# Query-times-decay products on GpSimd instead of VectorE, and GpSimd's late weight loads in the common order

## Chip, cores and metric

The kernel runs on 8 cores of one Trainium2 chip. The time is in device microseconds (us), that of the slowest core from the start of the program to its end; lower is better. A core has five engines with a queue of instructions each: TensorE (PE in the profile, its weight loads PEld), VectorE (DVE), ScalarE (ACT), GpSimd (POOL) and SyncE (SP). An engine takes its instructions strictly in order, and a wait on a semaphore holds everything behind it.

## What is computed

One layer of a diffusion backbone, for 32 context requests of 256 tokens and 4 latent requests of 1024, model width 1024. Cut to what matters here (retention and its surroundings):

```python
h = rmsnorm(x, norm1) * (1 + scale1) + shift1
q, k, v, g, hu, g_ret, g_hy = split(h @ w_in)
# retention, 4 heads, chunks of 128 tokens, forward; backward is the same on the flipped sequence
att = einsum('bhid,bhjd->bhij', qc, kc) * dmat
o = (einsum('bhij,bhjv->bhiv', att, vc)
     + einsum('bhid,bhdv->bhiv', qc, s) * q_decay[None, :, :, None])
s = s * chunk_decay + einsum('bhjd,bhjv->bhdv', kc * k_decay, vc)
# after both directions
y_ret = (silu(g) * head_groupnorm(o_f + o_b)) @ w_ret_o
y_hy = hyena(hu) @ w_hy_o
mix = sigmoid(g_ret) * y_ret + sigmoid(g_hy) * y_hy
x = x + gate1 * (mix @ w_out)
x = x + gate2 * ((silu(a) * b) @ w_ffn_out)      # a, b = split(modulated rmsnorm(x) @ w_ffn_in)
```

## The kernel before

Each core has 1536 tokens, in three sets of 512: "a", "b" (a latent sequence, or context requests) and "c" (two context requests). The features lie on the 128 partitions, so a matrix product of 1024 features for 128 outputs is eight matmuls of 128x512 that gather in one bank of PSUM. There are eight banks; from the projections on, the wide products take turns in the lower four, the retention in the upper four, and a product can start only when the engine that reads the bank's former content is done with it.

All engines walk through one list, ORDER, which `stage_order` writes. Its entries are stages such as `("q", "c", 1)`; each engine has a function for the stages that concern it and skips the others. `spread(dense, side)` lays a side list evenly between the entries of a dense one, and a `("pause",)` only takes up a place. So the list sets the order on TensorE, ScalarE and VectorE, and on GpSimd as far as GpSimd follows it.

The stages around the change, in their order:

- the projections of a and b, with the chain of states between them (`turn`, `kdec`, `kv`). SyncE writes eight new states to memory (nsf, nsb) as they come;
- the projections q and sg of set c, with the output of set a between them (`output_order("a")`). For each chunk of 128 tokens: `att` on TensorE makes the scores (L752), and `att` on VectorE multiplies them with the decay table into ATT (L1416), then the queries with the forward and the backward decays into QF and QB (L1421, L1422; for set c one product, L1419). `o` on TensorE (L766, L771, L772) is ATT x V, QF x forward state and QB x backward state. Then come `bn_stats` and `bn_aggr` on VectorE, `rstd` for a pair of chunks on ScalarE (L1081, L1083; it needs another function table, so an ACT_TABLE_LOAD stands ahead), `nmr` on VectorE, `on` on ScalarE (four small instructions of L1092 a chunk), and `got` on TensorE, a transpose (L780);
- the gates and the merge of set a (`gate` L791, `y` L807, which needs the weights w_ho), with the output of set b between them; then w_out (L818); the same for b with the output of c; for c alone; and the feed-forward layers of a, b and c (L837, L848).

QF and QB have two buffers each, so the products of chunk c overwrite those of chunk c - 2, and wait for its `o`; the first two of a set wait for the last two of the set before.

GpSimd does arithmetic in the first third (L1578, L1585, L1612 and others) and issues most weight loads (each one takes its queue some 0.9 us). It follows ORDER up to the first half of the gate weights, `("load", "gates", 0)`, in the middle of the projections. The later loads are written out behind its loop, with waits of their own: second half of the gate weights (L1624, L1625) once all eight new states have been written to memory, whose buffers it takes, then w_ho (L1671), w_o (L1673) once q of c is done, then the feed-forward weights (L1679, L1704):

```python
for i in range(2):
    pool.wait_ge(L_nf[i].sem, L_nf[i][3])
pool.wait_ge(P.sem, P["ada", 19])
half_gates(1)
pool.wait_ge(P.sem, P["v", "c", 3])
pool.dma_start(out=WHO, ...)
pool.wait_ge(P.sem, P["q", "c", 3])
pool.dma_start(out=WO, ...)
```

Of the kernel before, what the change touches and what calls it, by code (L numbers as in the profile page):

```python
# [16 lines left out]
DFF = 2816  # L17
# [108 lines left out]
def stage_order():  # L126
# [75 lines left out]
    def proj(name, t):  # L202
        return [(name, t, i) for i in range(4)]
# [6 lines left out]
    o += spread(proj("q", "c") + proj("sg", "c"), output_order("a"))  # L210
# [11 lines left out]
    o += wout("b")  # L222
    o += spread(merge("c"), norm2("b"), upto=9) + wout("c")
# [6 lines left out]
    o += spread(ffn1("a"), norm2("c"), upto=9) + ffn2("a")  # L230
# [14 lines left out]
def lay_out(known):  # L245
# [187 lines left out]
    def tensor_program(pe):  # L433
# [321 lines left out]
        def o_(t, c):  # L755
            ps = B.take("o", t, c, ring=HIGH)
            pe.wait_ge(*B.free("o", t, c))
            pe.wait_ge(V.sem, V["attm", t, c])
            if t == "c":
                pe.wait_ge(A.sem, A["cslot", c // 2, "b" if c % 2 == 0 else "f"])  # L760
            else:
                pe.wait_ge(A.sem, A["slot", "f", 7])
                pe.wait_ge(A.sem, A["slot", "b", 7])
            for h in range(4):
                out = ps[:, h * 128:(h + 1) * 128]
                pe.matmul(out, lhsT=ATT[c % 2][:, h, :], rhs=VT[t][:, c, h * 128:(h + 1) * 128], start=True, stop=False)  # L766
                if t == "c":
                    ins = pe.matmul(out, lhsT=QF[c % 2][:, h, :], rhs=SLC[c][:, h, :], start=False, stop=True)
                else:
                    i = c if t == "a" else 7 - c  # L770
                    pe.matmul(out, lhsT=QF[c % 2][:, h, :], rhs=SLF[i][:, h, :], start=False, stop=False)  # L771
                    ins = pe.matmul(out, lhsT=QB[c % 2][:, h, :], rhs=SLBK[7 - i][:, h, :], start=False, stop=True)  # L772
            ins.then_inc(P.sem, 1); P("o", t, c)
# [364 lines left out]
    def vector_program(v):  # L1138
# [268 lines left out]
        def att(t, c):  # L1407
            csl = slice(c * 128, (c + 1) * 128)
# [130 lines left out]
    def gpsimd_program(pool):  # L1539
# [86 lines left out]

        def load(what, i=None):
# [33 lines left out]
        stages = dict(sums=sums, sq=sq, diag=diag, halo=halo, halo_c=halo_c, edge=edge, inv2=inv2, tables=tables, load=load)  # L1661
# [3 lines left out]

        for i in range(2):
            pool.wait_ge(L_nf[i].sem, L_nf[i][3])
        pool.wait_ge(P.sem, P["ada", 19])
        half_gates(1)
        pool.wait_ge(P.sem, P["v", "c", 3])  # L1670
        pool.dma_start(out=WHO, in_=who_d.rearrange("(k p) n -> p k n", p=128)).then_inc(L_who.sem, 16); L_who("all")  # L1671
        pool.wait_ge(P.sem, P["q", "c", 3])
        pool.dma_start(out=WO, in_=wo_d.rearrange("(k p) n -> p k n", p=128)).then_inc(L_wo.sem, 16); L_wo("all")  # L1673


        def ffn_in(half, cb):
            w = 512 if cb < 5 else 256
            dst = (F1B if half else F1A)[cb]
            pool.dma_start(out=dst, in_=weights(wf1_d, half * DFF + cb * 512, w)).then_inc(L_f1[half][cb].sem, 16); L_f1[half][cb]("all")  # L1679

        pool.wait_ge(V.sem, V["got", "c", 3])
        ffn_in(0, 0)
        for i in range(4):
            pool.wait_ge(L_ns[i].sem, L_ns[i]["all"])
        ffn_in(1, 0)
        ffn_in(0, 1)
        ffn_in(1, 1)
        ffn_in(0, 5)
        ffn_in(1, 5)
        pool.wait_ge(P.sem, P["y", "b", 7, 1])  # L1690
        ffn_in(0, 2)
        pool.wait_ge(P.sem, P["y", "c", 7, 1])
        ffn_in(1, 2)
        ffn_in(0, 3)
        ffn_in(1, 3)
        ffn_in(0, 4)
        ffn_in(1, 4)
        row = 0
        for i, (off, n) in enumerate(F2U):
            if i == 3:  # L1700
                pool.wait_ge(P.sem, P["wo", "c", 7])
            if i == 4:
                pool.wait_ge(A.sem, A["h2", "c", 7])
            pool.dma_start(out=bf(off, n, 1024), in_=wf2_d[row * 128:(row + n) * 128, :].rearrange("(k p) n -> p k n", p=128)).then_inc(L_f2.sem, 16)  # L1704
            L_f2("all" if i == 4 else i)
            row += n
# [306 lines left out]
```

## Time and profile before

| what | value |
|---|---|
| time before, median of 3 runs | 999.73 us (997.18 to 1012.05) |
| the profiled execution's own time | 997.72 us |
| its span on the slowest core, core 1, to which all rows belong | 996.0 us |
| spans of the 8 cores | 982.4 to 996.0 us |
| mean granted TensorE clock of the 8 cores | 0.961 to 0.968 of full speed |

The span goes from the first to the last instruction; 1.7 us of the execution's time lie around it. In the rows, "idle before <-releaser" is how long the engine stood still ahead of an instruction, and what ended it. The granted clock is a share of 2.4 GHz: 1.00 in a stretch is 2.4 GHz all through, 0.50 is 1.2 GHz all through.

### The profile page before, as it was taken

How to read it: one execution, taken by the hardware profiler on the slowest of the kernel's cores; microseconds unless marked ns; L12 is line 12 of the kernel's file. 1: busy time of each engine (PE TensorE's matmuls, PEld its weight loads, DVE VectorE, ACT ScalarE, POOL GpSimd, SP SyncE). 2: the span in 40 equal slices, each digit the busy share in tenths (PEclk: the TensorE clock that was granted, in tenths of full speed). 3: DMA queues.
4: the chain of work that ended last, by engine and by line, in shares of the span. 5: the costliest groups of instructions: out<-in, count | busy, mean ns of one | idle time of the engine just before them, and what ended most of it. 6: DMA issues, size and time to landing. Idle time of an engine off the chain costs nothing.

```text
span 996.0 us, 14588 instructions; the slowest of 8 cores (982.4 to 996.0 us)
## 1 busy us (share of the span) xinstructions
PE 902.8 (91%) x4750; PEld 423.1 (42%) x4750; DVE 461.2 (46%) x868; ACT 373.2 (37%) x644; POOL 156.6 (16%) x262
## 2 busy tenths in 40 slices
PE   3486999999968899979987999999999999999994
PEld 1133344544533455445433444444444444444442
DVE  4778535455325816746557654531122222323224
ACT  1645455553752336456246453431113111131111
POOL 4245463322426010100000100200000000000000
PEclk9987799999999999999989999999999999999998
DMA  9991511307869692392313099999220002100022
GB/s 167 203 177 27 171 64 43 117 1 85 101 81 131 97 123 43 88 162 48 128 63 107 14 201 194 196 158 162 53 60 1 32 32 71 36 12 32 32 84 95
DMA packets 76913, 91.98 MB, mean 92 GB/s; under 512 B 3016, under 2 KB 54920, under 8 KB 76586
## 3 DMA queue, kind: packets, MB, share of 16 engines
q0 software_dynamic: 50032, 45.88, 33.8%
q1 hardware_dynamic: 26810, 45.18, 14.4%
q8 instruction: 41, 0.67, 0.3%
q14 instruction: 30, 0.25, 0.1%
HBM read 121.19 MB, written 15.73 MB: 137 GB/s over the span
## 4 chain that ended last, share of the span: by engine, by line
PE 79%; DVE 9%; DMA 5%; issue 3%; ACT 3%; POOL 0%; DVEq 0%; SPq 0%; ACTq 0%; POOLq 0%
PE ps L837 23%; PE ps L848 11%; PE ps L791 7%; PE ps L531 6%; PE ps L678 5%; PE ps L818 4%; PE ps L500 3%; PE ps L807 3%; PE ps L600 3%; DMA arena<-w_ho 2%; PE ps L671 2%; PE ps L615 1%; PE ps L513 1%; DMA arena<-w_ada 1%; PE ps L628 1%
## 5 line engine op out<-in xcount | busy, mean ns | idle before, releaser
L837 PE MATMUL ps<-arena 128*128 128x512 bf16 x1056 | 228.9, 379 | 0.0
L837 PEld LDWEIGHTS ps<-arena 128*128 128x128 bf16 x1056 | 103.3, 98 | 125.7 <-issue 1.7
L1505 DVE TENSOR_TENSOR arena<-ps,arena 128x512 bf16<-128x512 f32 x66 | 45.6, 692 | 165.0 <-PE ps L837 165.0
L848 PE MATMUL ps<-arena 128*128 128x512 bf16 x528 | 114.4, 379 | 0.0
L1122 ACT ACTIVATE arena<-ps 128x512 f32<-128x512 f32 x66 | 39.3, 595 | 146.8 <-PE ps L837 146.5
L791 PE MATMUL ps<-arena 128*128 128x512 bf16 x384 | 92.1, 396 | 2.2 <-ACT arena L1104 2.2
L1111 ACT ACTIVATE arena<-arena 128x512 f32<-128x512 f32 x48 | 30.2, 630 | 142.7 <-DVE arena L1481 123.7
L1481 DVE SCALAR_TENSOR_TENSOR arena<-ps,sm,arena 128x512 f32<-128x512 f32 x48 | 36.0, 751 | 98.6 <-PE ps L848 82.5
L848 PEld LDWEIGHTS ps<-arena 128*128 128x128 bf16 x528 | 51.7, 98 | 62.2
L678 PE MATMUL ps<-arena 128*128 128x512 bf16 x288 | 68.4, 385 | 1.6 <-DVE arena L1313 1.6
L531 PE MATMUL ps<-arena 128*128 128x512 bf16 x288 | 68.1, 388 | 1.7 <-DVE sm L1201 1.7
L791 PEld LDWEIGHTS ps<-arena 128*128 128x128 bf16 x384 | 38.3, 101 | 49.6 <-issue 10.1
L1454 DVE SCALAR_TENSOR_TENSOR arena<-arena,ps 128x512 f32<-128x512 f32 x48 | 32.0, 684 | 39.3 <-PE ps L807 30.8
L807 PE MATMUL ps<-arena 128*128 128x512 bf16 x192 | 45.4, 379 | 0.8 <-DMA arena<-w_ho 0.8
L1104 ACT ACTIVATE arena<-ps 128x512 f32<-128x512 f32 x48 | 28.0, 594 | 43.3 <-PE ps L791 36.3
L531 PEld LDWEIGHTS ps<-arena 128*128 128x128 bf16 x288 | 28.2, 100 | 34.9 <-issue 5.4
L818 PE MATMUL ps<-arena 128*128 128x512 bf16 x192 | 42.2, 379 | 0.5 <-DVE arena L1461 0.5
L1679 POOL DMA_DIRECT2D arena<-w_f x12 | 10.5, 902 | 193.0 <-DVE arena L1481 143.6
L678 PEld LDWEIGHTS ps<-arena 128*128 128x128 bf16 x288 | 27.4, 99 | 31.1 <-issue 4.0
L984 ACT ACTIVATE arena<-ps,sm 128x512 bf16<-128x512 f32 x36 | 25.8, 745 | 26.6 <-PE ps L556 20.3
L1051 ACT CAST arena<-ps 128x512 bf16<-128x512 f32 x36 | 20.9, 585 | 39.5 <-PE ps L678 27.6
L500 PE MATMUL ps<-arena 128*128 128x512 bf16 x136 | 34.4, 394 | 0.7 <-DVE sm L1191 0.7
(224 smaller groups left out, 1251.0 us busy)
## 6 DMA issues: line engine op xcount, KB each, us to landing
arena<-w_in POOLq DMA_DIRECT2D x11, 1024.0 KB, 19.7
arena<-w_f POOLq DMA_DIRECT2D x10, 1024.0 KB, 32.2
arena<-w_ada POOLq DMA_DIRECT2D x16, 512.0 KB, 9.8
arena<-xT SPq DMA_DIRECT2D x3, 2048.0 KB, 19.6
arena<-xT SPq DMA_DIRECT2D x24, 256.0 KB, 5.2
x1s<-arena SPq DMA_DIRECT2D x24, 256.0 KB, 7.3
arena<-x1s SPq DMA_DIRECT2D x24, 256.0 KB, 2.7
yT<-arena SPq DMA_DIRECT2D x24, 256.0 KB, 2.0
```

The source lines that it names most:

```text
L500: ins = pe.matmul(ps, lhsT=tab[:, q, n, :], rhs=EO[o][2 * i + q // 2], start=n == 0, stop=n == nT - 1 and q != 0)
L531: ins = pe.matmul(ps, lhsT=WHU[:, k, ch * 128:(ch + 1) * 128], rhs=HT[t][:, k, :], start=k == 0, stop=k == 7)
L678: ins = pe.matmul(ps, lhsT=w[:, k, h * 128:(h + 1) * 128], rhs=HT[t][:, k, :], start=k == 0, stop=k == 7)
L791: ins = pe.matmul(ps, lhsT=w[oc // 4][:, k, oc % 4 * 128:(oc % 4 + 1) * 128], rhs=HT[t][:, k, :], start=k == 0, stop=k == 7)
L807: ins = pe.matmul(ps, lhsT=w[:, k, oc * 128:(oc + 1) * 128], rhs=src[:, k, :], start=k == 0, stop=k == 3)
L818: ins = pe.matmul(ps, lhsT=WO[:, k, oc * 128:(oc + 1) * 128], rhs=MIXT[:, k, :], start=k == 0, stop=k == 7)
L837: ins = pe.matmul(ps, lhsT=w[cb][:, k, c:c + 128], rhs=HT[t][:, k, :], start=k == 0, stop=k == 7)
L848: ins = pe.matmul(ps, lhsT=WF2[k][:, oc * 128:(oc + 1) * 128], rhs=UT[:, k, :], start=k == 0, stop=k == 21)
L1122: act.activation(out=SA[ch % 2], in_=B["fa", t, ch], func=AF.Silu).then_inc(A.sem, 1); A("fa", t, ch)
L1454: v.scalar_tensor_tensor(out=tg, in0=tg, scalar=1.0, in1=B["y", t, oc, i], op0=ALU.add, op1=ALU.mult).then_inc(V.sem, 1); V("m", t, oc, i)
L1481: v.scalar_tensor_tensor(out=out, in0=B[stage, t, oc], scalar=g, in1=old, op0=ALU.mult, op1=ALU.add).then_inc(V.sem, 1); V(what, t, oc)
L1505: v.tensor_tensor(out=UT[:, ch, :], in0=B["fb", t, ch], in1=SA[ch % 2], op=ALU.mult).then_inc(V.sem, 1); V("ut", t, ch)
```

## The change

Two things change. The products QF and QB leave VectorE and become a stage `att` of GpSimd, in the same chunks and into the same buffers, QB ahead of QF; TensorE's `o` now waits for VectorE's ATT and for GpSimd's QF. And since GpSimd has to make them in the order of the list, the loads that were written out behind its loop become entries of the list, with the same waits.

```diff
-    o += spread(proj("q", "c") + proj("sg", "c"), output_order("a"))
+    o += [("load", "gates", 1)] + spread(proj("q", "c") + [("load", "wo")] + proj("sg", "c"), output_order("a"))
...
-    o += wout("b")
-    o += spread(merge("c"), norm2("b"), upto=9) + wout("c")
+    o += [("load", "ffn", 0)] + wout("b")
+    o += spread(merge("c"), norm2("b"), upto=9) + [("load", "ffn", 1)] + wout("c") + [("load", "ffn_out", i) for i in range(4)]
...
-    o += spread(ffn1("a"), norm2("c"), upto=9) + ffn2("a")
+    o += spread(ffn1("a"), norm2("c") + [("load", "ffn_out", 4)], upto=10) + ffn2("a")
...
-            pe.wait_ge(V.sem, V["attm", t, c])
+            pe.wait_ge(V.sem, V["att", t, c])
+            pe.wait_ge(G.sem, G["qf", t, c])
...
             v.tensor_tensor(out=ATT[c % 2], in0=heads(B["att", t, c]), in1=DM[back], op=ALU.mult).then_inc(V.sem, 1); V("att", t, c)
             B.emptied("dve", "att", t, c)
-            if t == "c":
-                v.tensor_tensor(out=QF[c % 2], in0=QT[t][:, :, csl], in1=QDFR if back else QDB, op=ALU.mult).then_inc(V.sem, 1); V("attm", t, c)
-            else:
-                v.tensor_tensor(out=QF[c % 2], in0=QT[t][:, :, csl], in1=QDF if t == "a" else QDFR, op=ALU.mult).then_inc(V.sem, 1); V("qf", t, c)
-                v.tensor_tensor(out=QB[c % 2], in0=QT[t][:, :, csl], in1=QDB if t == "a" else QDBR, op=ALU.mult).then_inc(V.sem, 1); V("attm", t, c)
...
+        def att(t, c):
+            csl = slice(c * 128, (c + 1) * 128)
+            back = t == "b" or (t == "c" and c % 2)
+            before = (t, c - 2) if c >= 2 else ((AFTER[t], 2 + c) if t != "a" else None)
+            if before:
+                pool.wait_ge(P.sem, P["o", *before])
+            if c == 0:
+                pool.wait_ge(A.sem, A["q", t, 3])
+            if t == "c":
+                pool.tensor_tensor(out=QF[c % 2], in0=QT[t][:, :, csl], in1=QDFR if back else QDB, op=ALU.mult).then_inc(G.sem, 1); G("qf", t, c)
+            else:
+                pool.tensor_tensor(out=QB[c % 2], in0=QT[t][:, :, csl], in1=QDB if t == "a" else QDBR, op=ALU.mult).then_inc(G.sem, 1); G("qb", t, c)
+                pool.tensor_tensor(out=QF[c % 2], in0=QT[t][:, :, csl], in1=QDF if t == "a" else QDFR, op=ALU.mult).then_inc(G.sem, 1); G("qf", t, c)
```

GpSimd's queue before, from the second half of the gate weights on (L1624, L1625 gate weights, L1671 w_ho, L1673 w_o, L1679 the first feed-forward weights):

```order
L1624 DMA arena<-w_in 128x8x512 [waits d_nf0,d_nf1,pe_done]
L1625 DMA arena<-w_in 128x8x512
L1671 DMA arena<-w_ho 128x4x1024 [waits pe_done]
L1673 DMA arena<-w_o 128x8x1024 [waits pe_done]
L1679 DMA arena<-w_f 128x8x512 [waits dve_done]
L1679 DMA arena<-w_f 128x8x512 [waits d_ns0,d_ns1,d_ns2,d_ns3]
L1679 DMA arena<-w_f 128x8x512 x2
L1679 DMA arena<-w_f 128x8x256 x2
```

And now (L1619, L1620 gate weights, L1660 w_ho, L1698 QB, L1699 QF, L1663 w_o; behind this piece come the eight products of set b and the four of set c, then the feed-forward weights):

```order
L1619 DMA arena<-w_in 128x8x512 [waits d_nf0,d_nf1,pe_done]
L1620 DMA arena<-w_in 128x8x512
L1660 DMA arena<-w_ho 128x4x1024 [waits pe_done]
L1698 TENSOR_TENSOR arena<-arena 128x512 [waits act_done]
L1699 TENSOR_TENSOR arena<-arena 128x512
L1698 TENSOR_TENSOR arena<-arena 128x512
L1699 TENSOR_TENSOR arena<-arena 128x512
L1698 TENSOR_TENSOR arena<-arena 128x512 [waits pe_done]
L1699 TENSOR_TENSOR arena<-arena 128x512
L1698 TENSOR_TENSOR arena<-arena 128x512 [waits pe_done]
L1699 TENSOR_TENSOR arena<-arena 128x512
L1663 DMA arena<-w_o 128x8x1024 [waits pe_done]
```

The products of set a stand behind the gate weights and w_ho, and w_o behind set a's last product.

TensorE, from the projection behind `o` of chunks 0 and 1 of set a on, before (L678 a projection of set c, L752 scores, L780 the transpose, L766 and L771 the start of `o` of chunk 2):

```order
L752 MATMUL ps<-arena 128x128 [waits dve_done]
L752 MATMUL ps<-arena 128x128 x3
L678 MATMUL ps<-arena 128x512 [waits act_done]
L678 MATMUL ps<-arena 128x512 x7
L752 MATMUL ps<-arena 128x128 [waits dve_done]
L752 MATMUL ps<-arena 128x128 x3
L780 MATMUL ps<-arena 128x128 [waits act_done]
L780 MATMUL ps<-arena 128x128 x3
L678 MATMUL ps<-arena 128x512 [waits act_done]
L678 MATMUL ps<-arena 128x512 x7
L766 MATMUL ps<-arena 128x128 [waits act_done,dve_done]
L771 MATMUL ps<-arena 128x128
```

And now (L781 is the transpose, L767, L772 and L773 are `o`):

```order
L752 MATMUL ps<-arena 128x128 [waits dve_done]
L752 MATMUL ps<-arena 128x128 x3
L678 MATMUL ps<-arena 128x512 [waits act_done]
L678 MATMUL ps<-arena 128x512 x7
L752 MATMUL ps<-arena 128x128 [waits dve_done]
L752 MATMUL ps<-arena 128x128 x3
L781 MATMUL ps<-arena 128x128 [waits act_done]
L781 MATMUL ps<-arena 128x128 x3
L767 MATMUL ps<-arena 128x128 [waits act_done,dve_done,pool_done]
L772 MATMUL ps<-arena 128x128
L773 MATMUL ps<-arena 128x128
```

The load of w_o takes a place among the dense entries, so the side stages behind it are spread anew: `o` of chunk 2 comes right behind the transpose of chunk 0, and the first sg projection behind it.

ScalarE around the first `rstd` of set a, before (L1051 copies of the q projections of set c, L1081 and L1083 `rstd`, L1092 `on`):

```order
L1051 CAST arena<-ps 128x512 [waits pe_done] x3
L866 ACT_TABLE_LOAD
L1081 ACTIVATE sm<-sm 128x8 [waits dve_done]
L1083 ACTIVATE sm<-sm 128x8 [waits act_done]
L1051 CAST arena<-ps 128x512 [waits pe_done]
L1092 ACTIVATE arena<-ps,sm 128x128 [waits dve_done]
L1092 ACTIVATE arena<-ps,sm 128x128 x7
L1051 CAST arena<-ps 128x512 [waits pe_done]
```

And now (L1052 the copies, L1082 and L1084 `rstd`, L1093 `on`):

```order
L1052 CAST arena<-ps 128x512 [waits pe_done] x4
L867 ACT_TABLE_LOAD
L1082 ACTIVATE sm<-sm 128x8 [waits dve_done]
L1084 ACTIVATE sm<-sm 128x8 [waits act_done]
L1093 ACTIVATE arena<-ps,sm 128x128 [waits dve_done]
L1093 ACTIVATE arena<-ps,sm 128x128 x3
L1052 CAST arena<-ps 128x512 [waits pe_done]
L1093 ACTIVATE arena<-ps,sm 128x128 x4
```

The first `rstd`, with the table load ahead of it, stands one copy later than before, and a copy stands between `on` of chunk 0 and of chunk 1.

## Rows read from the trace of the kernel before

**Rows 1.** The page's first part: busy us, share of the span, instructions.

```profile
PE 902.8 (91%) x4750; PEld 423.1 (42%) x4750; DVE 461.2 (46%) x868; ACT 373.2 (37%) x644; POOL 156.6 (16%) x262
```

**Rows 2.** Timeline at 417 us: start, length, engine, line, [idle before, releaser].

```profile
417.05 0.42 DVE L1422 TENSOR_TENSOR arena<-arena 128x512 bf16<-128x512 bf16 x1
...
417.82 0.22 PE L766 MATMUL ps<-arena 128*128 128x128 bf16 x1 [1.65 <-DVE arena L1422]
...
419.13 0.22 PE L766 MATMUL ps<-arena 128*128 128x128 bf16 x1 [0.47 <-DVE sm L1433]
...
419.73 0.88 POOL L1624 DMA_DIRECT2D arena<-w_in  x1 [58.19 <-DMA nsb<-arena]
...
421.47 0.78 POOL L1671 DMA_DIRECT2D arena<-w_ho  x1
```

**Rows 3.** GpSimd's arithmetic, one row a line: count, then ns min/median/max.

```profile
L1612 POOL TENSOR_TENSOR arena<-arena x8: 1147/1156/1603, 307.8 to 322.5; 128x512 bf16<-128x512 f32 x8
...
L1578 POOL TENSOR_TENSOR arena<-arena x16: 1028/1038/1482, 27.9 to 79.8; 128x512 f32<-128x512 f32 x16
...
L1585 POOL TENSOR_SCALAR arena<-arena,sm x36: 592/610/1044, 81.3 to 199.4; 128x128 bf16<-128x128 bf16 x36
...
L1593 POOL TENSOR_SCALAR arena<-arena,sm x24: 306/312/315, 112.5 to 215.8; 128x4 bf16<-128x4 bf16 x24
```

**Rows 4.** VectorE's forward products of L1421, the same view.

```profile
L1421 DVE TENSOR_TENSOR arena<-arena x8: 414/416/417, 416.7 to 458.0; 128x512 bf16<-128x512 bf16 x8
```

**Rows 5.** Timeline at 319 to 325 us, GpSimd and VectorE (columns as in rows 2).

```profile
319.20 4.95 POOL L1612 TENSOR_TENSOR arena<-arena 128x512 bf16<-128x512 f32 x4 [4.29 <-DVE arena L1310]
...
323.05 1.64 DVE L1274 TENSOR_TENSOR arena<-arena 128x1024 bf16<-128x1024 bf16 x1
...
324.80 0.69 DVE L1276 TENSOR_TENSOR arena<-arena 128x1024 bf16<-128x1024 bf16 x1
```

**Rows 6.** Timeline of TensorE, 419 to 452 us (columns as in rows 2).

```profile
419.79 1.89 PE L678 MATMUL ps<-arena 128*128 128x512 bf16 x8
...
428.11 5.34 PE L678 MATMUL ps<-arena 128*128 128x512 bf16 x24
...
436.06 0.38 PE L780 MATMUL ps<-arena 128*128 128x128 bf16 x4 [2.60 <-ACT arena L1092]
...
437.45 0.38 PE L780 MATMUL ps<-arena 128*128 128x128 bf16 x4 [1.01 <-ACT arena L1092]
...
437.79 5.28 PE L791 MATMUL ps<-arena 128*128 128x512 bf16 x16
...
444.27 1.89 PE L807 MATMUL ps<-arena 128*128 128x512 bf16 x8 [0.75 <-DMA arena<-w_ho]
...
446.66 3.62 PE L791 MATMUL ps<-arena 128*128 128x512 bf16 x16
```

**Rows 7.** Timeline of ScalarE, 421 to 428 us (columns as in rows 2).

```profile
421.71 0.30 ACT L1081 ACTIVATE sm<-sm 128x8 f32<-128x8 f32 x1 [3.55 <-DVE sm L1436]
...
422.21 0.57 ACT L1051 CAST arena<-ps 128x512 bf16<-128x512 f32 x1
422.68 2.91 ACT L1092 ACTIVATE arena<-ps,sm 128x128 bf16<-128x128 f32 x8
...
426.79 1.28 ACT L866 ACT_TABLE_LOAD   x1 [0.73 <-PE ps L678]
```

**Rows 8.** Stretches of TensorE: us, busy (instructions), granted clock, DMA share, GB/s.

```profile
98.00:105.00 7.00, 6.26 (x18) 0.50 0.93 300
436.00:440.00 4.00, 2.93 (x14) 0.72 1.08 177
```

**Rows 9.** Timeline of the last group's chunks, 531 to 545 us (columns as in rows 2).

```profile
531.80 0.41 DVE L1419 TENSOR_TENSOR arena<-arena 128x512 bf16<-128x512 bf16 x1
...
532.47 0.22 PE L766 MATMUL ps<-arena 128*128 128x128 bf16 x1 [1.23 <-DVE arena L1419]
...
544.38 0.58 PE L780 MATMUL ps<-arena 128*128 128x128 bf16 x4 [3.50 <-ACT arena L1092]
```

More of the change, by code:

```diff
@@ L1407, in att @@
         def att(t, c):
-            csl = slice(c * 128, (c + 1) * 128)
             back = t == "b" or (t == "c" and c % 2)
@@ L1625, in half_gates, with ffn_in @@
             pool.dma_start(out=WGH[i], in_=weights(win_d, 4608 + i * 512, 512)).then_inc(L_gh[i].sem, 16); L_gh[i]("all")
+        def ffn_in(half, cb):
+            w = 512 if cb < 5 else 256
+            dst = (F1B if half else F1A)[cb]
+            pool.dma_start(out=dst, in_=weights(wf1_d, half * DFF + cb * 512, w)).then_inc(L_f1[half][cb].sem, 16); L_f1[half][cb]("all")
         def load(what, i=None):
@@ L1650, in load @@
                 pool.dma_start(out=WRO, in_=wro_d.rearrange("(k p) n -> p k n", p=128)).then_inc(L_wro.sem, 16); L_wro("all")
-            elif what == "gates":
+            elif what == "gates" and i == 0:
                 pool.wait_ge(P.sem, P["cinv2", 1, 1])
                 half_gates(0)
+            elif what == "gates":
+                for x in range(2):
+                    pool.wait_ge(L_nf[x].sem, L_nf[x][3])
+                pool.wait_ge(P.sem, P["ada", 19])
+                half_gates(1)
+                pool.wait_ge(P.sem, P["v", "c", 3])
+                pool.dma_start(out=WHO, in_=who_d.rearrange("(k p) n -> p k n", p=128)).then_inc(L_who.sem, 16); L_who("all")
+            elif what == "wo":
+                pool.wait_ge(P.sem, P["q", "c", 3])
+                pool.dma_start(out=WO, in_=wo_d.rearrange("(k p) n -> p k n", p=128)).then_inc(L_wo.sem, 16); L_wo("all")
+            elif what == "ffn" and i == 0:
+                pool.wait_ge(V.sem, V["got", "c", 3])
+                ffn_in(0, 0)
+                for x in range(4):
+                    pool.wait_ge(L_ns[x].sem, L_ns[x]["all"])
+                for half, cb in ((1, 0), (0, 1), (1, 1), (0, 5), (1, 5)):
+                    ffn_in(half, cb)
+                pool.wait_ge(P.sem, P["y", "b", 7, 1])
+                ffn_in(0, 2)
+            elif what == "ffn":
+                pool.wait_ge(P.sem, P["y", "c", 7, 1])
+                for half, cb in ((1, 2), (0, 3), (1, 3), (0, 4), (1, 4)):
+                    ffn_in(half, cb)
+            elif what == "ffn_out":
+                if i == 3:
+                    pool.wait_ge(P.sem, P["wo", "c", 7])
+                if i == 4:
+                    pool.wait_ge(A.sem, A["h2", "c", 7])
+                off, n = F2U[i]
+                row = sum(m for _, m in F2U[:i])
+                pool.dma_start(out=bf(off, n, 1024), in_=wf2_d[row * 128:(row + n) * 128, :].rearrange("(k p) n -> p k n", p=128)).then_inc(L_f2.sem, 16)
+                L_f2("all" if i == 4 else i)
@@ L1660, in gpsimd_program @@
         pool.wait_ge(L_hyb.sem, L_hyb["all"])
-        stages = dict(sums=sums, sq=sq, diag=diag, halo=halo, halo_c=halo_c, edge=edge, inv2=inv2, tables=tables, load=load)
+        stages = dict(sums=sums, sq=sq, diag=diag, halo=halo, halo_c=halo_c, edge=edge, inv2=inv2, tables=tables, load=load, att=att)
         for stage, *args in ORDER:
@@ L1664, in gpsimd_program @@
                 stages[stage](*args)
[L1666 to L1706, printed above, removed]
     def sync_program(sp):
```

## The prediction

> **What bounds the kernel now.** I read the page's busy shares first: TensorE is busy for 902.8 of 996.0 us, 91%, VectorE for 46%, GpSimd for 16% [rows 1]. So a microsecond is won only where TensorE stands idle or runs slow, and every microsecond that TensorE is made to wait is lost, unless a wait further on takes it up. Then I read TensorE's timeline, looking only at rows with an idle time in brackets, around the places where the change acts. For set a there are six: `o` of chunk 0 waits 1.65 us for the last product on VectorE (the row of L1422 ends at 417.47, `o` starts at 417.82, so the handover takes 0.35); `o` of chunk 1 waits 0.47 for a bank [rows 2]; two waits of 2.60 and 1.01 for `on`, and 0.75 for the load of w_ho [rows 6]; and one more that is no wait: the sixteen matmuls of the first gate take 5.28 us, the sixteen a little later 3.62 [rows 6]. In the stretch of the slow ones the granted clock is 0.72 [rows 8], between its levels 1.0 (2.4 GHz) and 0.5 (1.2 GHz), and TensorE had been nearly idle for 4 us before. That costs 5.28 - 3.62 = 1.66 us. For set b I found no idle row in front of `o`. For set c, `o` waits 1.23 for VectorE, and the transpose 3.50 for `on` [rows 9]. Last I looked at GpSimd's queue, since work goes there: the issue of the second half of the gate weights stands still until 419.73, until the last new state has landed in memory (its releaser is the DMA of nsb), and w_ho is issued at 421.47 [rows 2]. TensorE's `o` of set a began at 417.82, before either of them.
>
> **What goes.** 20 products leave VectorE: two for each chunk of a and b (16), one for each of c (4), at 0.416 us each [rows 4], 8.3 us in all. Nearly all lies beside TensorE's work. Set a's are dealt with below. Set b's go unnoticed, as TensorE does not wait there. In set c VectorE has a backlog ahead of `on`: three of the four products of about 0.33 us net (they start sooner after one another than they last; by the row of L1419, 0.41, it is 1.2 us in all) stand before it. I take 1.0 us off the 3.50, with 0 and 1.4 as its bounds: nothing if ScalarE's own work is late, 1.4 if each counts with its full length and a little of the wait goes with it.
>
> **What a product costs on GpSimd.** The trace of before has no product of two bf16 tiles there. The nearest row is L1612, 128x512, one bf16 and one f32 in, bf16 out: median 1.156, back to back 1.14. From below, L1578 with both inputs the same f32 tile: 1.038. From above, the bf16 row L1585: 0.610 for 128 columns against 0.312 for 4 in L1593, which is 2.4 ns a column, and 0.312 + 508 x 0.0024 = 1.53 for 512 [rows 3]. I take 1.14, as L1612 is a product of two tiles of this size.
>
> The Trainium skill ("GPSIMD Engine Reference", Engine selection) puts a two-input operation on GpSimd at about twice VectorE's time. Here rows 3 and 4 say 1.156 against 0.416, 2.8 times; by the page's factor four products would be an estimated 3.3 us, and the sum below 1.2 us smaller.
>
> **Where it stands in the queue.** This is the step that decides. The list has the gate weights and w_ho ahead of set a's products, so GpSimd, which had nothing to do, cannot start them before it is through with a wait for memory. w_ho is issued at 421.47 + 0.78 = 422.25. Two products: 424.5. With the handover of 0.35, `o` of chunk 0 starts at 424.85 instead of 417.82: +7.0. The next two products end at 426.8, `o` of chunk 1 starts at 427.15 instead of 419.13: +8.0. TensorE has nothing else meanwhile: the next projection stands behind both in its queue, and after it the rest of the program.
>
> **The slow clock behind it.** TensorE idles from 416.2 to 424.85. After 4 us of near idleness the next sixteen wide matmuls cost 1.66 us more [rows 6, 8]; so I give the next eight, q of chunk 2, 1.89 + 1.66 = 3.55.
>
> **The chain from there to the first gate.** `o` of chunk 1 is followed by q after 0.66 (419.79 - 419.13) [rows 2, 6], so q runs from 427.8 to 431.35. On ScalarE `rstd` now stands behind the copy of that q: copy 0.57, table load 1.28 [rows 7], 433.2. From the start of `rstd` to that of `on` it was 422.68 - 421.71 = 0.97: 434.2. `on` of a chunk is half of 2.91: 435.65. The copy of the next q lies between: 436.2. `on` of chunk 1: 437.7. `o` of chunk 2 needs the bank that this frees and has no projection ahead of it any more: 438.05. Its 0.66, an sg projection of 1.89, a transpose of 0.35 and `o` of chunk 3 of 0.66 bring TensorE to 441.6 for the next sg projections, which began at 428.11: +13.5. At the end a little comes back, as the second `rstd` now stands ahead of a silu copy: sg (PE done 440.6), table 1.28 and silu 0.6, table 1.28: `rstd` at 443.8; 0.55 for it, table 1.28, two silus of 0.6 and 2.91 for two `on`: 449.75; the last transpose at 449.95 instead of 437.45, +12.5.
>
> **The sum.** From +12.5 I take the slow clock of the first gate, 1.66 (TensorE idles for only 2.4 us in two pieces before it now), and the 0.75 for w_ho, which lands at 444.2 as before and is needed at about 454; then the 1.0 of set c. 12.5 - 1.66 - 0.75 - 1.0 = +9.1. The load of w_o moves behind the products, to about 434; its use is behind the eight gates and merges of set a, and each gate alone is 3.62 us of TensorE: nothing. The feed-forward loads keep their place behind GpSimd's last product and their waits: nothing. Sets b's and c's products stand in GpSimd's queue with nothing ahead of them but their own wait for `o` two chunks back; two take 2.3 us and dense work of several us lies between: nothing, as long as that cover stands; without it up to 2.3 a pair. On the profiled execution's own 997.72 us this gives 1006.8; on the median of 999.73, 2.0 above it, 1008.8. I predict 1007.
>
> The bounds: a product at 1.04 to 1.53 moves the +8.0 by -0.4 to +1.6. The clock costs nothing or 1.66 after the long wait, and comes back before the gate or doesn't: -1.66 to +1.66. Set c -0.4 to +1.0. Together 9.1 - 2.5 = +6.6 to 9.1 + 4.3 = +13.4, 1004.3 to 1011.1 on the profile's base, 1013 on the median's.
>
> **A rule that speaks against the change.** At 319 us four products of GpSimd take 4.95 instead of 4 x 1.14 = 4.6, and the VectorE product of L1274, which starts at 323.05, takes 1.64, where L1276 of the same shape takes 0.69 once GpSimd is through [rows 5]. So the two engines can slow each other. The same skill page (Specifications) says that they share an SBUF interface, with contention when a VectorE instruction has two SBUF inputs. By that rule nothing is added in set a, where VectorE's work beside the products reads PSUM; by the bare row one of the four products could take 1.6, +0.45. It is within the range either way.
>
> **Rivals.** *Swallowed:* the waits that stand there anyway (2.60, 1.01, 0.75) and the slow first gate (1.66), 6.0 in all, take up most of the +8.0, because `on` follows sooner than I reckon; 8.0 - 6.0 - 1.0 = +1.0, 998.7. For it: those waits are real rows. Against: they hang on the same `rstd`, which hangs on `o` of chunk 1. 0.12. *Faster:* GpSimd gets to set a's products in time, since the states land before `o` is due. Then set a gains 1.65 + 0.47, set c 1.0 to 4.7, and the clock up to 1.66 more: 992. It decides when w_ho is issued before about 414, and the row has it at 421.47. 0.04. *Slower by over 2%:* the clock stays at 1.2 GHz through the starved stretch until the gates are done. It did for 7 us at 98 us, with TensorE busy for 6.26 of them [rows 8]. There are 64 wide matmuls until then, 14.5 us at full clock (64 x 3.62 / 16); all at half makes +14.5 - 1.66 more, +22, 1019.7. It takes a new wait of 4 us every few us. 0.06. *The change doesn't move the queue* (GpSimd's order is as before): the listing of its queue says otherwise.
>
> **Chances.** My case 0.78 (with its own range 1004 to 1013), swallowed 0.12, faster 0.04, slower 0.06. The range reaches from 1000, which takes in the swallowed case on the median's base (1000.7), up to 1015, 2 us above the upper bound. About 2% is what a measurement of this kernel can tell from no change, that is 20 us. Faster by more: 0.01; slower by more: 0.07; within: 0.92.
>
> **What would show it.** Right: GpSimd's first product starts at the end of the w_ho issue, 2.5 us behind the last state's landing; `o` of chunk 0 waits for POOL for some 8.5 us; products of 1.1 to 1.2; the gap to before is 7 us at `o`, 12 at the last transpose, 10 at the first `y`, 9 from set c on; VectorE's busy time 8 us smaller, GpSimd's 23 larger; no other wait for POOL. Wrong: `o` of set a released by VectorE, a product at 1.5 and more, waits for POOL in sets b or c, or a gap that closes behind set a.

## The result, and the profile after

| | before | after |
|---|---|---|
| median of the runs | 999.73 us | 1010.64 us |
| ratio, 95% interval | | 1.0123 [1.0114, 1.0132] |
| spans of the 8 cores in the profiled execution | 982.4 to 996.0 us | 1003.5 to 1013.0 us |
| mean granted clock of the 8 cores | 0.961 to 0.968 | 0.953 to 0.960 |

The ratio leaves disturbed executions out, so it is not the quotient of the two medians. It makes some 12.3 us; 1007 was predicted, with 1000 to 1015 as the range. The rows of before belong to core 1, which ended last there; now core 0 does. I read core 1 again, so that like stands beside like: 996.0 became 1009.2, +13.2.

The page's first part for the slowest core, which answers to [rows 1]:

```profile
PE 910.4 (90%) x4750; PEld 426.3 (42%) x4750; DVE 456.4 (45%) x848; ACT 373.5 (37%) x644; POOL 180.0 (18%) x282
```

GpSimd has its 20 products and 23.4 us more, VectorE 20 instructions fewer and only 4.8 us less. TensorE makes the same 4750 matmuls and is busy for 7.6 us more (5.4 on core 1, 908.2 against 902.8): part of the loss is no waiting, but slower work.

GpSimd's timeline on core 1, which answers to the last two of [rows 2] (start, length, engine, line, [idle before, releaser]; L1619 is the first of two loads of the late gate weights, L1660 is w_ho, L1698 and L1699 are the products QB and QF, L1663 is w_o):

```profile
418.58 0.88 POOL L1619 DMA_DIRECT2D arena<-w_in  x1 [57.74 <-DMA nsb<-arena]
...
420.32 0.78 POOL L1660 DMA_DIRECT2D arena<-w_ho  x1
421.08 1.19 POOL L1698 TENSOR_TENSOR arena<-arena 128x512 bf16<-128x512 bf16 x1
422.20 1.18 POOL L1699 TENSOR_TENSOR arena<-arena 128x512 bf16<-128x512 bf16 x1
...
433.16 0.95 POOL L1663 DMA_DIRECT2D arena<-w_o  x1 [3.17 <-PE ps L752]
```

The queue stands still for 57.74 us, until the last state is in memory, issues three loads, and only then makes the first product. The eight products of set a follow one another every 1.11 us. The grouping by line for QF, with who waited for it:

```profile
L1699 POOL TENSOR_TENSOR arena<-arena x8: 1142/1152/1600, 422.2 to 464.4; 128x512 bf16<-128x512 bf16 x8
...
  PE ps L767: 9.0, 2
```

TensorE waited for GpSimd twice in the whole program, 9.0 us in all, both times in set a. Its timeline, the answer to [rows 2, 6] (L767 is `o`, L678 a projection of set c, L781 the transpose, L792 a gate):

```profile
423.74 0.26 PE L767 MATMUL ps<-arena 128*128 128x128 bf16 x1 [8.27 <-POOL arena L1699]
...
425.94 0.26 PE L767 MATMUL ps<-arena 128*128 128x128 bf16 x1 [0.76 <-POOL arena L1699]
...
427.18 3.36 PE L678 MATMUL ps<-arena 128*128 128x512 bf16 x8
...
430.60 1.89 PE L678 MATMUL ps<-arena 128*128 128x512 bf16 x8
...
435.27 0.38 PE L781 MATMUL ps<-arena 128*128 128x128 bf16 x4 [2.56 <-ACT arena L1093]
437.48 0.26 PE L767 MATMUL ps<-arena 128*128 128x128 bf16 x1 [1.82 <-ACT arena L1093]
...
438.71 2.72 PE L678 MATMUL ps<-arena 128*128 128x512 bf16 x8
...
442.16 5.34 PE L678 MATMUL ps<-arena 128*128 128x512 bf16 x24
449.27 0.38 PE L781 MATMUL ps<-arena 128*128 128x128 bf16 x4 [1.77 <-ACT arena L1093]
450.68 0.58 PE L781 MATMUL ps<-arena 128*128 128x128 bf16 x4 [1.02 <-ACT arena L1093]
451.06 5.10 PE L792 MATMUL ps<-arena 128*128 128x512 bf16 x16
```

`o` of chunk 0 begins at 423.74 instead of 417.82. The waits for `on` were three before: the 2.60 and 1.01 of [rows 6], and one of 0.74 at the transpose of chunk 0, which the prediction didn't list. Now there are four: 2.56, 1.82, 1.77 and 1.02. Eight wide matmuls take 1.89 us at full clock; here the first eight after the long wait take 3.36, the eight at 438.71 take 2.72, and the sixteen of the first gate 5.10 (5.28 before). The stretches of TensorE, which answer to [rows 8] (us, busy and instructions of PE, PEld, DVE, ACT and POOL, granted clock, DMA share, GB/s):

```profile
424.00:428.00 4.00, 3.24 (x26) 2.47 (x24) 1.71 (x11) 0.00 (x0) 4.00 (x5) 0.50 1.11 141
428.00:432.00 4.00, 4.00 (x18) 1.74 (x17) 0.82 (x7) 1.35 (x2) 2.00 (x2) 0.73 1.15 152
436.00:440.00 4.00, 2.52 (x16) 1.72 (x17) 1.29 (x5) 0.91 (x3) 0.87 (x1) 0.62 1.10 182
452.00:456.00 4.00, 4.00 (x16) 1.54 (x15) 0.06 (x1) 0.60 (x1) 0.00 (x0) 0.74 0.39 67
```

After the idle stretch the clock is at 1.2 GHz (0.50) for four microseconds with TensorE busy for 3.24 of them; it is below 2.4 GHz twice more, at 436 and 452, each time just after the short waits.

ScalarE's timeline, the answer to [rows 7] (L1052 copies of q, L1082 and L1084 `rstd`, L1093 `on`):

```profile
430.63 0.59 ACT L1052 CAST arena<-ps 128x512 bf16<-128x512 f32 x1 [14.48 <-PE ps L678]
431.24 1.28 ACT L867 ACT_TABLE_LOAD   x1
432.53 0.30 ACT L1082 ACTIVATE sm<-sm 128x8 f32<-128x8 f32 x1
432.92 0.21 ACT L1084 ACTIVATE sm<-sm 128x8 f32<-128x8 f32 x1
433.50 1.51 ACT L1093 ACTIVATE arena<-ps,sm 128x128 bf16<-128x128 f32 x4 [0.37 <-DVE sm L1436]
434.89 0.60 ACT L1052 CAST arena<-ps 128x512 bf16<-128x512 f32 x1
435.36 1.55 ACT L1093 ACTIVATE arena<-ps,sm 128x128 bf16<-128x128 f32 x4
```

`rstd` stands behind the copy of a q that TensorE could only begin at 427.18, and a copy stands between the two `on`, as the order says. Last, set c on core 1, the answer to [rows 9] (L1696 is GpSimd's product, L1456 a product on VectorE with two inputs in SBUF, L1416 the scores times the decay table):

```profile
544.75 0.22 PE L767 MATMUL ps<-arena 128*128 128x128 bf16 x1 [1.00 <-DVE arena L1416]
...
547.68 1.16 POOL L1696 TENSOR_TENSOR arena<-arena 128x512 bf16<-128x512 bf16 x1 [1.02 <-PE ps L769]
...
548.25 1.13 DVE L1456 TENSOR_TENSOR arena<-arena 128x512 bf16<-128x512 f32 x1
...
556.30 0.48 PE L781 MATMUL ps<-arena 128*128 128x128 bf16 x4 [3.14 <-ACT arena L1093]
...
559.50 5.46 PE L792 MATMUL ps<-arena 128*128 128x512 bf16 x16 [0.58 <-ACT arena L1105]
...
560.93 0.69 DVE L1456 TENSOR_TENSOR arena<-arena 128x512 bf16<-128x512 f32 x1
```

The waits there went from 1.23 and 3.50 to 1.00 and 3.14. The VectorE product that falls beside one of GpSimd takes 1.13 instead of 0.69.

Where the 13.2 us of core 1 arise, by the starts of marked instructions in the two timelines:

| stretch, core 1 | before | after | difference | predicted |
|---|---|---|---|---|
| issue of the late gate weights | at 419.73 | at 418.58 | -1.15 | 0 |
| from it to `o` of set a | -1.9 | 5.2 | +7.1 | +7.0 |
| from there to the first gate | 20.0 | 27.3 | +7.3 | +5.5 |
| from there to the first `y` | 6.5 | 5.4 | -1.1 | -2.4 |
| from there to w_out of a | 42.7 | 42.7 | 0 | 0 |
| from there to w_out of b (with set c's output) | 78.7 | 78.9 | +0.2 | -1.0 |
| from there to w_out of c | 57.8 | 58.6 | +0.8 | 0 |
| from there to the end | 372.6 | 372.6 | 0 | 0 |

The second line is 5.2 us on all eight cores, where before it was -1.3 to -1.9. The last but one varies by itself, 56.3 to 58.2 over the cores before and 57.2 to 61.2 after; I did not study it. The place of the loss is three stretches around set a. From the issue of the late gate weights to the first `y`, which I call the passage, it was 24.5 us before on core 1 and is 37.9 after: +13.3 (37.86 less 24.54). Over the eight cores it was 23.9 to 25.4 and is 37.8 to 38.3.

### The profile page after: what moved, and what is told of

It is laid out like the page before. It is cut to its first block, busy times and chain, and to the rows that moved or that the text cites. A ratio compares the mean times of both kernels' runs of the same rounds, so it can differ in the third digit from the quotient of the medians.

```text
span 1013.0 us, 14613 instructions; the slowest of 8 cores (1003.5 to 1013.0 us)
## 1 busy us (share of the span) xinstructions
PE 910.4 (90%) x4750; PEld 426.3 (42%) x4750; DVE 456.4 (45%) x848; ACT 373.5 (37%) x644; POOL 180.0 (18%) x282
## 4 chain that ended last, share of the span: by engine, by line
PE 79%; DVE 8%; ACT 4%; DMA 4%; issue 4%; POOL 1%; DVEq 0%; SPq 0%; ACTq 0%; POOLq 0%
PE ps L838 22%; PE ps L849 11%; PE ps L792 7%; PE ps L531 5%; PE ps L678 5%; PE ps L819 4%; PE ps L500 3%; PE ps L808 3%; PE ps L600 2%; PE ps L671 2%; DMA arena<-w_ada 2%; PE ps L513 1%; PE ps L615 1%; DMA x1s<-arena 1%; DVE arena L1178 1%
## 5 line engine op out<-in xcount | busy, mean ns | idle before, releaser
L792 PE MATMUL ps<-arena 128*128 128x512 bf16 x384 | 94.4, 402 | 3.8 <-ACT arena L1105 3.8
L849 PEld LDWEIGHTS ps<-arena 128*128 128x128 bf16 x528 | 51.6, 98 | 62.3
L678 PE MATMUL ps<-arena 128*128 128x512 bf16 x288 | 70.5, 394 | 1.6 <-DVE arena L1314 1.6
L792 PEld LDWEIGHTS ps<-arena 128*128 128x128 bf16 x384 | 38.9, 103 | 52.8 <-issue 14.7
L1105 ACT ACTIVATE arena<-ps 128x512 f32<-128x512 f32 x48 | 28.1, 595 | 44.7 <-PE ps L792 40.7
L678 PEld LDWEIGHTS ps<-arena 128*128 128x128 bf16 x288 | 28.2, 102 | 32.8 <-issue 7.0
L1052 ACT CAST arena<-ps 128x512 bf16<-128x512 f32 x36 | 20.8, 584 | 53.9 <-PE ps L678 42.0
L985 ACT ACTIVATE arena<-ps,sm 128x512 bf16<-128x512 f32 x36 | 25.8, 746 | 26.6 <-PE ps L556 20.3
```

What stands on the lines that cost most here:

```text
L678: ins = pe.matmul(ps, lhsT=w[:, k, h * 128:(h + 1) * 128], rhs=HT[t][:, k, :], start=k == 0, stop=k == 7)
L792: ins = pe.matmul(ps, lhsT=w[oc // 4][:, k, oc % 4 * 128:(oc % 4 + 1) * 128], rhs=HT[t][:, k, :], start=k == 0, stop=k == 7)
L849: ins = pe.matmul(ps, lhsT=WF2[k][:, oc * 128:(oc + 1) * 128], rhs=UT[:, k, :], start=k == 0, stop=k == 21)
```

## The experiments

My theory after these rows has two parts: the products of set a come late because of what stands ahead of them in GpSimd's queue; and the entry for w_o respaces the list, so that `rstd` and `on` of set a come later. The rivals: the price of a product on GpSimd, contention between the two engines, or something else in the passage. Four kernels take out one part, both, or add one alone. The length of the passage on core 1 is read beside each ratio.

**Products ahead of the late weights.** The entry for the second half of the gate weights, with w_ho, goes behind the products of chunks 0 and 1.

```diff
-    o += [("load", "gates", 1)] + spread(proj("q", "c") + [("load", "wo")] + proj("sg", "c"), output_order("a"))
+    part = spread(proj("q", "c") + [("load", "wo")] + proj("sg", "c"), output_order("a"))
+    part.insert(part.index(("att", "a", 1)) + 1, ("load", "gates", 1))
+    o += part
```

> The changed kernel, with the second half of the gate weights issued behind the products of set a's chunks 0 and 1 instead of ahead of them. Theory (queue order): both pairs of products are made long before TensorE comes, o of chunk 0 is released by VectorE, some 0.7 us earlier than in the kernel before (one product of 0.69 ahead of it instead of 0.69 + 0.42 + 0.42), and the 7.1 us at o are gone. What stays is the stretch from o to the first gate, 27.3 us instead of 20.0, less its share of slow clock (1 to 2 us): 1.003 to 1.006 of the kernel before. Rival (GpSimd is too slow or disturbs VectorE for these products, wherever they stand): about as the changed kernel, 1.010 to 1.013.

Measured: ratio 1.0045 [1.0030, 1.0060], 1002.29 against 998.00 us; the passage takes 28.4 us instead of 37.9. `o` of chunk 0 no longer waits for GpSimd and starts 2.1 us ahead of the issue of the gate weights. So the queue costs 9.5 us of the passage on core 1, and 7.8 to 9.6 over the cores; the theory's first part holds. What remains is 4 us on core 1, and 3.9 to 6.1 over the cores: the passage is 28.4 us on cores 0, 1 and 4 and 30.0 to 30.1 on the other five, where the stretch from the first gate to the first `y` takes 1.5 to 1.9 us longer. One row in it I had not thought of. VectorE's `nmr` (L1438, a tiny instruction of 8 columns) beside GpSimd's products, and the transpose that waits behind it by way of `on`:

```profile
415.67 1.19 POOL L1701 TENSOR_TENSOR arena<-arena 128x512 bf16<-128x512 bf16 x1
415.83 2.15 DVE L1438 SCALAR_TENSOR_TENSOR sm<-sm 128x8 f32<-128x8 f32 x1 [2.14 <-ACT sm L1086]
...
419.84 0.38 PE L783 MATMUL ps<-arena 128*128 128x128 bf16 x4 [4.54 <-ACT arena L1095]
```

It takes 2.15 us there, and 0.17 in the kernel before.

**Spread as before.** The load of w_o is put behind chunk 3, where it takes no place among the dense entries; the late weights stay ahead of the products.

```diff
+    part = spread(proj("q", "c") + proj("sg", "c"), output_order("a"))
+    part.insert(part.index(("att", "a", 3)) + 1, ("load", "wo"))
+    o += [("load", "gates", 1)] + part
```

> The changed kernel, with the side stages of set a spread as in the kernel before; the load of w_o stands behind the scores of chunk 3 and takes no place among the dense entries. Theory (the place of the w_o entry costs 3 to 6 us of its own, because rstd comes behind one more copy and o of chunk 2 has no projection ahead of it): o of set a waits as long as in the changed kernel (8.2 us), but the stretch from o to the first gate falls from 27.3 to 21 to 24 us: 1.006 to 1.010. Rival (that stretch is long because o is late and the clock slow, not because of the order): it stays at 26 to 27 us, 1.011 to 1.013.

Measured: 1.0085 [1.0068, 1.0103], 1007.07 us; passage 33.7. `o` waits as long as in the changed kernel:

```profile
420.41 0.27 PE L769 MATMUL ps<-arena 128*128 128x128 bf16 x1 [8.54 <-POOL arena L1701]
```

But from `o` to the first gate it is 22.4 us instead of 27.3. The respacing costs 4.2 us of the passage, 3.7 to 4.4 over the cores; the second part holds.

**Both.**

```diff
+    part = spread(proj("q", "c") + proj("sg", "c"), output_order("a"))
+    part.insert(part.index(("att", "a", 3)) + 1, ("load", "wo"))
+    part.insert(part.index(("att", "a", 1)) + 1, ("load", "gates", 1))
+    o += part
```

> Both edits: the products of chunks 0 and 1 ahead of the gate weights, and the side stages spread as in the kernel before. Theory: neither term is left; set a gains up to 1 us on the kernel before, set c some 0.5 us: 0.998 to 1.000. Products of chunks 2 and 3 now stand behind w_ho and end at about 424.5 and 426.8 on the scale of the kernel before, where o of these chunks came at 426.6 and 427.4: at most 1 us of wait. Rival (GpSimd itself is the cost): above 1.005.

Measured: 1.0020 [1.0007, 1.0033], 1000.59 us; passage 28.0. A miss, if a small one: the theory's two causes are gone, and the passage is still 3.4 us too long: 4.7 more between `o` and the first gate (24.7 us; 20.0 before), of which 1.3 comes back before the first `y`. The timeline shows where:

```profile
416.64 1.20 POOL L1701 TENSOR_TENSOR arena<-arena 128x512 bf16<-128x512 bf16 x1
416.75 3.34 DVE L1439 SCALAR_TENSOR_TENSOR sm<-sm 128x8 f32<-128x8 f32 x1 [0.81 <-ACT sm L1087]
417.76 1.18 POOL L1702 TENSOR_TENSOR arena<-arena 128x512 bf16<-128x512 bf16 x1
418.87 1.18 POOL L1701 TENSOR_TENSOR arena<-arena 128x512 bf16<-128x512 bf16 x1
419.98 1.17 POOL L1702 TENSOR_TENSOR arena<-arena 128x512 bf16<-128x512 bf16 x1
420.18 2.90 ACT L1096 ACTIVATE arena<-ps,sm 128x128 bf16<-128x128 f32 x8 [3.07 <-DVE sm L1439]
...
421.94 0.38 PE L784 MATMUL ps<-arena 128*128 128x128 bf16 x4 [4.38 <-ACT arena L1096]
```

`nmr` starts 0.11 us after the first of four products that follow one another, and ends at 420.09, just after the fourth has begun. `on` waits for it for 3.07 us and TensorE 4.38 for `on`. It was 3.33 to 3.67 us long over the eight cores. It has two inputs in SBUF.

**The respacing alone.** The kernel before, with a pause where w_o's entry would be.

```diff
-    o += spread(proj("q", "c") + proj("sg", "c"), output_order("a"))
+    o += spread(proj("q", "c") + [("pause",)] + proj("sg", "c"), output_order("a"))
```

> The kernel before, VectorE's products and GpSimd's loads untouched, with one pause among the dense entries between the q and sg projections of set c, so that the side stages of set a are spread as in the changed kernel. Theory (the re-spread costs by itself): the stretch from o of chunk 0 to the first gate goes from 20.0 to 23 to 25 us, 1.003 to 1.005. Rival (it is only the late o and the clock): within 0.5 us of 20.0, 1.000.

Measured: 1.0027 [1.0015, 1.0039], 1001.28 us; passage 27.6, so +3.1 without any product moved. The size is at the edge of what was expected: the stretch from `o` to the first gate is 25.1, the forecast said 23 to 25, and the ratio is a little under the forecast 1.003. The waits it makes are of the kind seen in the changed kernel, at the transpose of chunk 0 and at `o` of chunk 2:

```profile
420.70 0.38 PE L780 MATMUL ps<-arena 128*128 128x128 bf16 x4 [2.71 <-ACT arena L1092]
...
422.63 0.26 PE L766 MATMUL ps<-arena 128*128 128x128 bf16 x1 [1.55 <-ACT arena L1092]
```

The third kernel left a question of its own: is it `nmr` beside the products? Three more kernels ask it.

**Products behind `nmr`.** As "both", and GpSimd's products of chunk 2 of set a also wait for the first `nmr`.

```diff
+            if t == "a" and c == 2:
+                pool.wait_ge(V.sem, V["nmr", "a", 0])
```

> The kernel e3 with one wait more: GpSimd's products of set a's chunk 2 (and so chunk 3) also wait for nmr, VectorE's instruction of 128x8 that took 3.3 us in e3 and 0.17 in the kernel before. Theory (a VectorE instruction with two SBUF inputs is held while GpSimd's products run back to back): nmr is at 0.17 again, the wait for on falls from 4.4 to 1 us or less, the stretch from o of chunk 0 to the first y from 29.9 to 25.5 or 26 us, 0.998 to 1.000 of the kernel before. Rival (nmr was slow for another reason, such as the order of VectorE's stages or the load of w_ho): it stays above 1 us, and so does the ratio, at 1.002 to 1.004.

Measured: 1.0001 [0.9988, 1.0013], 997.08 against 997.35 us; passage 24.7, as before the change. On core 1:

```profile
421.84 0.17 DVE L1439 SCALAR_TENSOR_TENSOR sm<-sm 128x8 f32<-128x8 f32 x1 [0.81 <-ACT sm L1087]
422.16 1.15 POOL L1703 TENSOR_TENSOR arena<-arena 128x512 bf16<-128x512 bf16 x1 [0.20 <-DVE sm L1439]
...
423.86 0.38 PE L784 MATMUL ps<-arena 128*128 128x128 bf16 x4 [1.22 <-ACT arena L1096]
```

The same products, of the same length, a little later, and nothing is left of the loss in the passage (24.0 to 25.8 us over the cores, against 27.8 to 28.0 in "both"). The intervals of the two ratios touch, so it is the passage that tells the two kernels apart.

**Idle products added to the kernel before.** It keeps its products on VectorE; GpSimd gets four more of the same size, of the two decay tables into unused buffers, behind the issue of w_ho. Their result is used by nothing.

```diff
+        pool.wait_ge(P.sem, P["o", "a", 1])
+        for i in range(4):
+            pool.tensor_tensor(out=bf(100352 + 512 * i, 4, 128), in0=QDF, in1=QDB, op=ALU.mult).then_inc(G.sem, 1); G("idle", i)
```

> The kernel before with four products more on GpSimd, 128x512 bf16 of two constant tables into unused memory, right behind the issue of w_ho; nobody needs them but a much later wait. VectorE keeps its own products. Theory (held while GpSimd's products run back to back): they start at about 422.2 on the scale of the kernel before, just ahead of nmr at 422.4, so nmr takes 2 to 4.5 us instead of 0.17, on comes as much later, and the kernel is 1.002 to 1.005. Rival (GpSimd's products only slow VectorE while they overlap, by a half or so): nmr stays below 0.5 us, 0.999 to 1.001.

Measured: 1.0051 [1.0032, 1.0070], 1003.94 us; passage 27.8, +3.3:

```profile
417.59 4.50 POOL L1676 TENSOR_TENSOR arena<-arena 128x512 bf16<-128x512 bf16 x4
...
418.18 2.85 DVE L1443 SCALAR_TENSOR_TENSOR sm<-sm 128x8 f32<-128x8 f32 x1 [0.81 <-ACT sm L1085]
...
422.88 0.38 PE L780 MATMUL ps<-arena 128*128 128x128 bf16 x4 [3.30 <-ACT arena L1094]
```

Only ScalarE waits for the last of them, in front of an instruction that also waits for `o` of set b's last chunk, some 40 us later; and TensorE still loses. The ratio is above what the passage makes (3.3 us would be 1.0033), but its interval reaches down to that. So GpSimd's arithmetic alone, beside that one instruction, delays it. Together the two kernels show the cause of the 3.4 us from both sides: with the overlap taken away the loss of 3.4 is gone, with the overlap alone added it is there.

**Sets b and c alone.** Set a's products stay on VectorE, those of b and c are made by GpSimd, the list is that of "both", so the spread is that of before. The two products of a chunk are put back into VectorE's stage for set a; those lines aren't shown.

```diff
-            pe.wait_ge(V.sem, V["att", t, c])
-            pe.wait_ge(G.sem, G["qf", t, c])
+            if t == "a":
+                pe.wait_ge(V.sem, V["qb", t, c])
+            else:
+                pe.wait_ge(V.sem, V["att", t, c])
+                pe.wait_ge(G.sem, G["qf", t, c])
...
         def att(t, c):
+            if t == "a":
+                return
```

> Only the products of sets b and c on GpSimd, set a's on VectorE as in the kernel before; loads in the common order, side stages spread as in the kernel before. Theory: set a is as before; sets b and c gain a few tenths at on of set c and lose them to VectorE instructions that GpSimd holds up: 0.998 to 1.001, the stretch from the first w_out of a to that of b 77.5 to 79 us. Rival 1 (relief of VectorE counts there): 76 to 77.5 us and 0.997 or less. Rival 2 (holding up costs there): above 80 us, 1.002 or more.

Measured: 0.9992 [0.9981, 1.0002], 996.38 us. The passage is 24.2 us, and from w_out of a to that of b it is 75.2 to 78.9 over the cores against 77.2 to 79.3. Relieving VectorE of 12 products gives nothing that can be told from zero.

| kernel | passage, core 1 | passage, 8 cores | `o` after the gate weights' issue, core 1 | `o` to first gate, core 1 | ratio |
|---|---|---|---|---|---|
| before | 24.5 | 23.9 to 25.4 | -1.9 | 20.0 | 1 |
| changed | 37.9 | 37.8 to 38.3 | 5.2 | 27.3 | 1.0123 |
| products first | 28.4 | 28.4 to 30.1 | -2.1 | 26.6 | 1.0045 |
| spread as before | 33.7 | 33.6 to 34.2 | 5.2 | 22.4 | 1.0085 |
| both | 28.0 | 27.8 to 28.0 | -1.9 | 24.7 | 1.0020 |
| both, behind `nmr` | 24.7 | 24.0 to 25.8 | -2.1 | 20.1 | 1.0001 |
| respacing alone | 27.6 | 27.1 to 28.1 | -1.4 | 25.1 | 1.0027 |
| idle products | 27.8 | 27.8 to 28.1 | -1.5 | 24.2 | 1.0051 |
| b and c alone | 24.2 | 23.8 to 25.7 | -1.4 | 20.0 | 0.9992 |

The costs do not add plainly. Where the products are early, `nmr` is held; where they are late, as in the changed kernel and in "spread as before", `nmr` comes when they are through or nearly so (at most 0.29 us). Taking the lateness out therefore gains 5.7 us from "spread as before" to "both", and 9.0 once `nmr` is free as well.

## Why the prediction was right, and where it missed

*What bounds the kernel.* TensorE, and lost time there is not given back: `y` to the end differs by 1.0 us in 552 on core 1. Right.

*The queue decides.* Right, and to 0.1 us: +7.1 for a predicted +7.0 at `o` of chunk 0. Shown by "products ahead of the late weights", which takes 9.5 us out of the passage on core 1 (7.8 to 9.6 over the cores). GpSimd's order, not its speed, makes this term: the first product starts as w_ho's issue ends.

*The price of a product.* 1.14 was taken from another product of that size; the medians are 1.152 to 1.154, the starts 1.11 apart. Right. The Trainium skill ("GPSIMD Engine Reference", Engine selection) has about twice VectorE's time; the rows say 1.152 against 0.416, 2.8 times, and `o` came when the higher price has it come.

*The slow clock behind the wait.* q was given 3.55 us and took 3.36. Right.

*The chain to the last transpose.* Its shape is right, each wait of the chain is there; its size missed. It was to add 5.5 to the 7.0, and added 7.3. Set against the predicted times less the 1.15 that core 1 was early, `on` started 0.45 us late, `o` of chunk 2 0.6, and the three sg projections 1.7. About half of the miss is the one sg projection at 438.71: I gave it 1.89, and it took 2.72, as TensorE had by then stood idle twice, for 2.56 and 1.82, and its clock in that stretch was 0.62. I had charged one slow spell after the wait and none for the waits that follow from it.

*The clock's 1.66 given back at the first gate.* This step failed. The sixteen matmuls take 5.10 us for 5.28. I had argued that TensorE idles for only 2.4 us in two pieces ahead of it; it idled for 1.77 and 1.02, 2.8 us, and the clock in 452 to 456 was 0.74. The 0.75 of w_ho did go. In the kernel with the respacing alone the gate stretch is 3.9 us on core 1, so there the clock was given back, behind waits of 1.47 and 1.01. But the length of the waits doesn't settle it to the accuracy of a forecast: in "products first" the stretch is 3.9 us on core 1, behind 1.57 and 1.02, and 5.6 on core 7, behind 1.60 and 1.02. What decides between the two was not tried, so this term was a choice between two values and not something that could be worked out.

*Set c's 1.0.* Failed too: +0.2 on core 1. The two waits became shorter by 0.23 and 0.36, and the first gate behind them slower, 5.46 us against 5.00. One reason is in the row at 548.25, where a VectorE product beside GpSimd's takes 0.44 us more. "Sets b and c alone" bears out that nothing measurable is to be had there.

*VectorE's busy time.* 4.8 us less where 8 were expected. The 20 products are gone; 8.3 us of them went, and on core 1 L1456 takes 1.3 us more in all, with a longest of 1549 ns and a median of 692. The rest, some 2 us, is in small instructions of the first third, where nothing was changed; I did not follow it.

*The contention rule.* I wrote that nothing is added in set a, because VectorE reads PSUM there. That is true of `att`, `bn_stats` and the product behind the transpose, and overlooks `nmr`, whose inputs both lie in SBUF. In the changed kernel the mistake cost nothing by luck: L1436 there takes 166 ns, as the products were through by 430.0 and `nmr` came at 433.2. In "both" and with the idle products it cost 3.4 and 3.3 us of the passage, and in "products first" 0.8 on core 1, if that is set beside the respacing alone (28.4 against 27.6). On five of the other cores that comparison gives 2.0 to 2.9, because the clock wasn't given back at the gate there, so this last price is not well known. The Trainium skill ("GPSIMD Engine Reference", Specifications) names exactly this case, VectorE instructions with two SBUF inputs, and the traces agree.

Altogether 9.1 was summed and 12.3 measured. The misses of the terms have one sign, 1.8 + 1.3 + 1.2 = 4.3 us, and with the 0.8 of the open stretch, 0.1 at `o` and the 1.15 by which core 1 was early they make its 13.2: 9.1 + 4.3 + 0.8 + 0.1 - 1.15. The 12.3 lies inside the bounds of the sum, 6.6 to 13.4, which had the clock not given back and set c without gain at their upper end; the chain's second slow spell was in none of them. Of the rivals, "swallowed" and "faster" are out by the rows. "Slower by over 2%" needed the clock to stay at 1.2 GHz until the gates were done; it fell three times instead, for a few microseconds each.

What stays open is the stretch from w_out of b to that of c, which is 56.3 to 62.3 us long over the cores and kernels. It adds some noise of a few microseconds to every single execution; its cause was not studied.

## What to carry to other kernels

An engine's queue that carries both loads with long waits and arithmetic is only as early as the last wait ahead of the arithmetic: read its releaser and its end before giving it work that another engine waits for. Moving work off an engine that is not the bound is worth nothing where TensorE waits for a chain and not for that engine's backlog, here 0.9992 with the products of b and c moved and 1.0001 with all of them moved in the best order that was tried. And a load that takes a place in a list that is spread evenly is not free: one such place cost 0.27% with nothing else changed.

## What the hardware showed unexpectedly

A VectorE instruction of 8 columns with two inputs in SBUF took 0.17 us alone and 1.99 to 3.67 us beside GpSimd's products that follow one another without a gap. It is not slowed in proportion. In "both" it started with the first of four products and ended at 420.09, the last one having started at 419.98; with the idle products it ended at 421.03, the last one having started at about 417.59 + 3 x 1.11 = 420.92; in "products first" it started beside the second of four and ended at 417.98, the last one having started at 417.88. Each time it ended 0.10 or 0.11 us after the start of the last product of the run, and in "both" it did so on all eight cores. On three of them it had even started 0.07 to 0.23 us before the run's first product, as the profile dates it. So its length went by what was left of GpSimd's run, and not by its own size. Why it gets through at that point these traces don't say. The delay goes both ways where both instructions are large: in the changed kernel the VectorE product of L1456 that started at 459.29 took 1.55 us instead of 0.69, and GpSimd's product at 460.25 beside it took 1.60 instead of 1.15. VectorE instructions with an input in PSUM beside the same products kept their length. The rows of the changed kernel between 424 and 430, all beside products:

```profile
425.29 0.89 DVE L1428 BATCH_NORM_STATS2 sm<-ps 128x6 f32<-128x128 f32 x4 [8.59 <-PE ps L773]
426.28 0.38 DVE L1431 BATCH_NORM_AGGREGATE sm<-sm 128x2 f32<-128x6 f32 x4
427.55 0.89 DVE L1428 BATCH_NORM_STATS2 sm<-ps 128x6 f32<-128x128 f32 x4 [0.90 <-PE ps L773]
```

In "both", the same two groups take 0.89 and 0.38 as well where GpSimd makes no product. The second of them reads one input from SBUF, so it is the second SBUF input that seems to matter; that was not tried by itself.
